# Norm and transposes of the sliding heads' outputs moved into the last projection, and a new order of the early output pieces

## The edit

The norm factor of the sliding heads is made and applied in step 20 rather than in steps 22 and 23. Their transposes and evictions are moved behind pieces 4 and 6 of group 8, in two halves that share banks 2 and 3. After the projection, early pieces stand behind steps 25, 27 and 29 (one each), 32 and 33 (one each) and 34 (two); the eighth comes after the second transposes. The splits that prepare pieces move to steps 24, 26, 28, 30 and 33, and one of the three that came behind the second evictions now comes ahead of them.

```diff
-EARLY = (25, 26, 27, 28, 31, 33)
+EARLY = {25: 1, 27: 1, 29: 1, 32: 1, 33: 1, 34: 2}
+
+SPLITS = {24: 3, 26: 4, 28: 5, 30: 6, 33: 7}
...
     if n == 1:
-        return [p, p + 1, 2 - p, 3 - p, 4, 5, 6, 7][q]
+        return [p, p + 1, p, p + 1, 4, 5, 6, 7][q]
...
@@ ScalarE, head(i)
-                if i in (19, 21):
-                    b = (i - 19) // 2
-                    out_squares(range(0, NH), b, stat[:, 4 + 2 * b:5 + 2 * b])
-                if i == 22:
+                if i == 19:
+                    for b in range(NB):
+                        out_squares(range(0, NH), b, stat[:, 4 + 2 * b:5 + 2 * b])
+                if i == 20:
                     act.wait_ge(swa_mean, 1)
                     act.activation(half_stat(0), half_stat(0), ACT.Sqrt).then_inc(swa_root, 1)
...
@@ ScalarE and VectorE, group 8 and after
+            def last_sides(j, n):
+                if j % 2:
+                    head(8 + 4 * n + j // 2)
+                elif n == 3 and j >= 4:
+                    out_phase(range(2 * j - 8, 2 * j - 4))
...
             for i in range(24, 2 * NH + 3):
                 head(i)
-                if i == 24:
-                    out_phase(range(8))
-                if i in EARLY:
-                    split(early + EARLY.index(i) + SLOTS - 1)
+                if i in SPLITS:
+                    split(early + SPLITS[i])
...
             scale_part(work, work, 2, head_factor)
+            split(early + 8)
             out_phase(range(8, KC))
-            for j in (6, 7):
-                split(early + j + SLOTS - 1)
+            for j in (9, 10):
+                split(early + j)
...
@@ VectorE, head(i)
+                if i == 20:
+                    dve.wait_ge(squares, 4)
+                    dve.tensor_scalar(half_stat(0), half_stat(0), 1.0 / D_SWA, EPS, ALU.mult, ALU.add).then_inc(swa_mean, 1)
...
-                if i == 22:
-                    dve.wait_ge(squares, 4)
-                    dve.tensor_scalar(half_stat(0), half_stat(0), 1.0 / D_SWA, EPS, ALU.mult, ALU.add).then_inc(swa_mean, 1)
-                if i == 23:
+                if i == 20:
                     dve.wait_ge(swa_root, 1)
...
@@ TensorE
                     if q == 0:
-                        pe.wait_ge(banks_free, evacuated(READER[1] - 1))
+                        pe.wait_ge(banks_free, evacuated(READER[1] - 2))
+                    if q == 2:
+                        pe.wait_ge(loT_done, KC + 4)
...
+            def last_sides(j, n):
+                if j % 2:
+                    head(8 + 4 * n + j // 2)
+                elif n == 3 and j >= 4:
+                    out_phase(range(j - 4, j - 2))
+
+            for n, g in enumerate((5, 6, 7, 8)):
+                group(g, "T", side=lambda j, n=n: last_sides(j, n))
+            pe.wait_ge(loT_done, KC + 8)
+            pe.wait_ge(banks_free, evacuated(READER[1] - 1))
+            early = 0
             for i in range(24, 2 * NH + 3):
                 head(i)
-                if i == 24:
-                    out_phase(range(4))
-                if i in EARLY:
-                    j = EARLY.index(i)
-                    out_piece(GROUP["w_out_a"][j // 4], j % 4, 0)
-            for j in (6, 7):
-                out_piece(GROUP["w_out_a"][j // 4], j % 4, 0)
+                for _ in range(EARLY.get(i, 0)):
+                    out_piece(GROUP["w_out_a"][early // 4], early % 4, 0)
+                    early += 1
             out_phase(range(4, 8))
+            out_piece(GROUP["w_out_a"][1], 3, 0)
```

More of the change, by code:

```diff
@@ L636, in k_halves @@
                                ACT.Copy).then_inc(banks_free, 1)
[L638 to L641, removed]
             def out_phase(chunks):
@@ L652, in out_phase @@
                         ins.then_inc(hiT_done, 1)
+            def last_sides(j, n):
[4 more added lines that the diff above has]
+            for n, g in enumerate((5, 6, 7, 8)):
+                dst = qbT[:, 4 * (n // 2):4 * (n // 2) + 2, :].rearrange("p a b -> p (a b)")
+                group(g, side=lambda j, n=n: last_sides(j, n),
+                      take=lambda g=g, n=n, dst=dst: k_halves(g, 4 * (n // 2)) if n % 2 else copy_out(dst, g))
             early = FIRST_PIECE[GROUP["w_out_a"][0]]
@@ L1129, in k_halves @@
                                 ).then_inc(banks_free, 1)
[L1131 to L1134, removed]
             def out_phase(chunks):
@@ L1144, in out_phase @@
                                              op0=ALU.mult, op1=ALU.subtract).then_inc(loT_done, 1)
+            def last_sides(j, n):
+                if j % 2:
+                    head(8 + 4 * n + j // 2)
+                elif n == 3 and j >= 4:
+                    out_phase(range(2 * j - 8, 2 * j - 4))
+            for n, g in enumerate((5, 6, 7, 8)):
+                dst = qbT[:, 4 * (n // 2) + 2:4 * (n // 2) + 4, :].rearrange("p a b -> p (a b)")
+                group(g, side=lambda j, n=n: last_sides(j, n),
+                      take=lambda g=g, n=n, dst=dst: k_halves(g, 4 * (n // 2) + 2) if n % 2 else copy_out(dst, g))
             early = FIRST_PIECE[GROUP["w_out_a"][0]]
@@ L1771, in _ @@
                 group(g, "tok", side=lambda j, g=g: head(4 * (g - 3) + j // 2) if j % 2 else None)
-            for n, g in enumerate((5, 6, 7, 8)):
-                group(g, "T", side=lambda j, n=n: head(8 + 4 * n + j // 2) if j % 2 else None)
             def out_phase(quads):
```

## The computation

```python
h = rmsnorm(x, pre_mix_g[l])
q_a, k_a, v_a, q_b, k_b, v_b, f_b = jnp.split(h @ w_in[l], cuts, axis=-1)
o_a = swa_sink_attention(q_a, k_a, v_a, sinks[l])        # heads 0..15 of the kernel
o_b = forgetting_attention(q_b, k_b, v_b, log_f)         # heads 16..31
o_a = rmsnorm(o_a.reshape(B, S, D_SWA), grp_swa_g[l])
o_b = rmsnorm(o_b.reshape(B, S, D_FOX), grp_fox_g[l])
mix = jnp.concatenate([o_a, o_b], axis=-1) @ w_out[l]
x = x + rmsnorm(mix, post_mix_g[l])
```

## Baseline

| | |
|---|---|
| median of 3 runs | 1687.4 us (1687.11 to 1690.27) |
| profiled execution, its own time | 1686.7 us |
| its span in the profile | 1684.6 us |
| mean granted clock of TensorE | 0.992 |
| busy: TensorE, VectorE, ScalarE | 98%, 60%, 52% |
| last projection (group 8), about | 219 to 249 us |
| steps 24 to 34 and the eight early pieces | 249 to 304 us |
| first transposes, in step 24 | 254.6 to 256.5 us |
| second transposes | 304 to 306 us |

### Profiler output for the unedited kernel

The page is one execution under the profiler, slowest core; times in us unless marked ns, Lnnn a source line. Parts: engine busy times, 40 slices in busy tenths (PEclk is TensorE's granted clock), DMA queues, the critical chain, the costliest instruction groups (busy, mean ns, idle before and its releaser), DMA issues.

```text
span 1684.6 us, 28655 instructions
## 1 busy us (share of the span) xinstructions
PE 1646.5 (98%) x11182; PEld 1502.5 (89%) x11182; DVE 1007.3 (60%) x1439; ACT 880.6 (52%) x1267; POOL 21.8 (1%) x46
## 2 busy tenths in 40 slices
PE   8999998999999999999999999989999999999996
PEld 7989997879999999999998888878998888898885
DVE  5566656556666666666664444474666455775565
ACT  6355555546555555445554444353534695655455
POOL 3000000000000000000000000010000000000000
PEclk9999998999999999999999999999999999999999
DMA  6654542454666666666665665555566547555541
GB/s 208 204 154 142 159 134 86 162 182 135 188 189 189 198 199 199 196 190 194 192 219 175 206 200 184 182 151 164 163 187 173 158 148 248 183 179 175 194 156 63
DMA packets 154575, 295.11 MB, mean 175 GB/s; under 512 B 13428, under 2 KB 15624, under 8 KB 153592
## 3 DMA queue, kind: packets, MB, share of 16 engines
q1 hardware_dynamic: 153512, 289.76, 55.7%
q0 software_dynamic: 944, 4.14, 0.7%
q10 hardware_dynamic: 32, 0.01, 0.0%
HBM read 291.51 MB, written 2.10 MB: 174 GB/s over the span
## 4 chain that ended last, share of the span: by engine, by line
PE 93%; DVE 4%; ACT 2%; issue 1%; DMA 0%; ACTq 0%; SPq 0%; DVEq 0%
PE bank L1565 29%; PE bank L1567 29%; PE bank L1566 29%; PE upper L1707 1%; PE upper L1880 1%; ACT junk L547 1%; PE upper L1724 0%; DVE hT_lo L968 0%; PE bank L1621 0%; DVE w_lo L937 0%; ACT w_hi L489 0%; DMA x_tok<-in_x 0%; PE upper L1621 0%; DVE biased L1033 0%; PE upper L1738 0%
## 5 line engine op out<-in xcount | busy, mean ns | idle before, releaser
L937 DVE TENSOR_TENSOR w_lo<-raw,w_hi 128x1024 fp32r<-128x1024 f32 (+1 forms) x548 | 654.6, 1209 | 532.5 <-ACT w_hi L489 530.7
L489 ACT ACTIVATE w_hi<-raw 128x1024 fp32r<-128x1024 f32 (+1 forms) x548 | 568.5, 1050 | 559.6 <-PE bank L1567 548.9
L1565 PE MATMUL bank<-hT_hi,w_hi 128*128 128x256 f32 x2272 | 631.7, 278 | 1.4 <-DVE hT_lo L968 1.3
L1566 PE MATMUL bank<-hT_lo,w_hi 128*128 128x256 f32 x2272 | 628.7, 277 | 0.0
L1567 PE MATMUL bank<-hT_hi,w_lo 128*128 128x256 f32 x2272 | 628.7, 277 | 0.0
L1565 PEld LDWEIGHTS bank<-hT_hi,w_hi 128*128 128x128 f32 x2272 | 426.9, 188 | 2.8 <-issue 1.7
L1566 PEld LDWEIGHTS bank<-hT_lo,w_hi 128*128 128x128 f32 x2272 | 427.4, 188 | 0.0
L1567 PEld LDWEIGHTS bank<-hT_hi,w_lo 128*128 128x128 f32 x2272 | 426.8, 188 | 0.0
L1565 PE MATMUL bank<-w_hi,hT_hi 128*128 128x512 f32 x608 | 240.0, 395 | 1.0 <-DVE w_lo L937 0.8
L1567 PE MATMUL bank<-w_hi,hT_lo 128*128 128x512 f32 x608 | 236.8, 390 | 0.0
L1566 PE MATMUL bank<-w_lo,hT_hi 128*128 128x512 f32 x608 | 236.6, 389 | 0.0
(11 more groups left out here) (370 smaller groups left out, 1199.5 us busy)
## 6 DMA issues: line engine op xcount, KB each, us to landing
raw<-in_w_in SPq DMA_DIRECT2D x180, 512.0 KB, 3.9
raw<-in_w_up SPq DMA_DIRECT2D x176, 512.0 KB, 4.5
raw<-in_w_down SPq DMA_DIRECT2D x80, 512.0 KB, 4.7
raw<-in_w_out SPq DMA_DIRECT2D x64, 512.0 KB, 4.4
raw<-in_w_xkv SPq DMA_DIRECT2D x16, 512.0 KB, 4.7
raw<-in_w_down SPq DMA_DIRECT2D x16, 256.0 KB, 3.1
raw<-in_w_xq SPq DMA_DIRECT2D x8, 512.0 KB, 3.6
raw<-in_w_xo SPq DMA_DIRECT2D x8, 512.0 KB, 4.8
```

The source lines that it names most:

```text
L489: act.activation(w_hi[:, s, at:at + n], raw[:, s, 0:n], ACT.Copy).then_inc(hi_ready, 1)
L937: dve.tensor_tensor(w_lo[:, s, at:at + n], raw[:, s, 0:n], w_hi[:, s, at:at + n].bitcast(F32), ALU.subtract).then_inc(lo_ready, 1)
L1565: pe.matmul(o, l_hi, r_hi, start=start, stop=False, skip_group_check=True)
L1566: pe.matmul(o, l_hi, r_lo, start=False, stop=False, skip_group_check=True)
```

## On the chip

Change in run time: -0.25%.

| | before | after |
|---|---|---|
| median | 1687.54 us (18 runs, 1685.05 to 1691.08) | 1683.38 us (18 runs, 1681.80 to 1685.89) |
| ratio, with its 95% interval | | 0.9975 (0.9968 to 0.9983) |
| profiled execution, its own time | 1686.7 us | 1683.36 us |
| its span | 1684.6 us | 1681.2 us |
| TensorE starts the second piece of `w_out_b` | 309.89 us | 305.58 us |

The kernel is 4.2 us faster by the medians. The last row is a mark in the trace: all the work that the change moves lies ahead of it in both kernels. It moved by 4.3 us, while the spans of the two profiled executions differ by 3.4 us. The mark also carries small differences from ahead of the change: the same head, well before the changed stretch, starts its softmax on VectorE at 206.09 us before and at 206.27 us after, so the changed stretch itself became 4.5 us shorter.

A forecast was written before the change was run, and what follows sets the result against it. TensorE sets the time while its inputs are there, so its idle time and low clock can be won: 4.9 - 1.7 = 3.2 us from waits plus 1.8 us of clock gives 5.0 us, hence 1682.4 us (1677.5 to 1686.8).

The forecast's parts named there:

- wait for the first lo parts, and its clock: Between last projection and second transposes: TensorE's 2.1 us wait for the first group's lo parts and its clock loss go, 3.3 us.
- wait for kbT: Near the last key projection's end: the 16 moved transposes, 1.9 us of TensorE, fill most of this 0.8 us wait.
- waits behind the second transposes: A piece kept for the time after the second transposes hides the 0.8 us wait for w_lo.
- waits within the heads: Heads 31 and 32 and the pairs: about 1.2 us given back, plus perhaps 0.5 us of small waits in pairs.
- low clock within the heads: Last six heads: 1.8 us added as won, their clock loss being likelier to shrink with pieces right behind the wait.
- a like clock loss: Heads 31 and 32: clock loss expected with TensorE's wait for normalised output, 3 to 4 us instead of 2.2.
- the split in step 30: Just before heads 31 and 32, which have no piece between them: TensorE waits 3 to 4 us instead of 2.2.
- The feared slower case: Two heads back to back expose each pair's softmax chain, 2 us each with clock down: 1691 us; slower by over 0.2%: 0.08.

## Looking back

### Why the prediction was nearly right, and where it wasn't

The prediction was 1682.4 us, 5.0 us faster; measured were 1683.38 us, 4.2 us faster.

**The main cause.** Moving the norm and the transposes of the sliding heads into the last projection is what makes the kernel faster. With this part alone the kernel took 1680.94 us, a ratio of 0.9964 (0.9951 to 0.9978); with the new order of pieces and splits alone it took 1687.72 us, a ratio of 0.9999 (0.9990 to 1.0008). In the kernel before, TensorE stood 2.1 us waiting for the lo parts of the transposed outputs and then ran 3.0 us of the first early piece at half clock (a granted clock of 0.50, to 263.4 us), which cost 1.5 us more. Both are gone when the transposes and evictions lie behind matmuls of the projection.

**The sum, term by term.** These are idle times of TensorE and work lost to the low clock, up to the second lower-half output piece, from the traces before and after:

| term | predicted | measured |
|---|---|---|
| wait for the first lo parts, and its clock | 3.3 us won | 2.1 + 1.5 = 3.6 us won |
| wait for kbT | most of 0.8 us won | 0.84 - 0.48 = 0.4 us won |
| waits behind the second transposes | 0.8 us won | 0.8 + 0.2 = 1.0 us won |
| waits within the heads | 1.2 + 0.5 = 1.7 us lost | (3.1 + 1.2) - 2.6 = 1.7 us lost |
| low clock within the heads | 1.8 us won | 3.2 - 2.7 = 0.5 us won |
| sum | 5.0 us won | 3.8 us won |

Between the same head ahead of the change and the start of the second piece of `w_out_b`, behind it, the stretch shrank from 103.8 to 99.3 us, by 4.5 us; 0.7 us of that is in none of these rows. That the total came out within 0.8 us of the forecast, although a term of 1.8 us was 1.3 us too large, is in part luck: two other terms were 0.5 us too low together, and 0.7 us came from no term at all.

**The step that missed** is the 1.8 us that it added because, as it put it, the clock loss of the last six heads was likelier to shrink "with pieces right behind the wait". It rested on no row, and the same paragraph had just reckoned with "a like clock loss". The low clock lasted 6.8 us both before (283.9 to 290.7 us) and after (281.1 to 287.9 us). The work that it met went from 6.4 to 5.5 us because the clock fell 1.4 us before TensorE went on after the change, and 0.4 us before it went on in the kernel before; at half clock such a stretch loses half its length. What stands right behind the wait doesn't matter: a piece runs at half clock there just as a head does. The Trainium skill, "TensorE: Matmul & The Clock Gate", "HAM oscillation — how this bites in real kernels", describes this pattern, a wait for inputs after which matmuls run cold, and reckons the loss as the throttled time times one half; the traces here agree: two matmuls of a piece start 0.43 us apart in the low-clock stretch and 0.23 us apart at full clock.

**A second, smaller miss** is the wait for kbT, the keys of the last heads. The prediction let the moved transposes fill it. They end before the projection's last piece begins, and cover nothing of it; the wait ends when VectorE has copied kbT, and this copy now starts only behind the moved evictions of lo parts. VectorE in the kernel after:

```profile
250.06 1.65 DVE L1145 SCALAR_TENSOR_TENSOR sT_lo<-bank,gains,sT_hi 128x256 fp32r<-128x256 f32 x4
251.63 0.67 DVE L1135 COPY kbT<-bank 64x512 f32<-64x512 f32 x1
252.32 0.69 DVE L1136 COPY kbT<-bank 64x512 f32<-64x512 f32 x1
```

In the kernel before, the copies started at 250.15 us behind a w_lo that had come late. So 0.4 us of the wait went instead of most of 0.8.

**What it had right.** A split is the preparation of one piece of weights: w_hi on ScalarE, then w_lo on VectorE. It said that the split in step 30 would make TensorE wait 3 to 4 us in step 32, as no piece stands between steps 30 and 32 to cover it: TensorE waited 1.2 + 2.2 = 3.4 us there. The run with this split moved to step 32, and nothing else changed, took 1677.23 us, 10.1 us under the kernel before: the waits of 3.4 us fell to 0.6 us, and the granted clock stayed at 1.00 among the heads. Its mark lies 9.7 us ahead of that of the kernel before, and 5.4 us of these had been held up by one split.

**What it didn't see.** It counted the new order of pieces as nearly neutral beside the move. By the waits the order costs: added to the move, it took away 1.0 us behind the second transposes (with the eighth piece put back ahead of them, the waits of 0.8 and 0.2 us came back, and the kernel took 1684.03 us) and added 2.0 us among the heads (2.3 us with the move alone, 4.3 us with the whole change). The mark is at 303.50 us with the move alone and at 305.58 us with the whole change. The other 1.0 us between them is low clock, 3.4 us long with the move alone and 6.8 us with the whole change, and that can't be put down to the order: with the order alone, the same waits of 1.2 and 2.2 us were followed by 3.4 us of it. By the times alone the cost isn't certain either, since the intervals of 0.9964 and 0.9975 overlap.

**The feared slower case**, 1691 us because each pair of heads in a row exposes the softmax chain, didn't come. In the pairs that have a piece behind them TensorE waited 0.4 to 0.5 us at most, and the clock held.

### What to carry to other kernels

When two engines that feed a third run in program order, ask of every piece of preparation which urgent instruction it stands in front of: here one conversion of 1.0 us on ScalarE and 1.2 us on VectorE, needed only several steps later, cost 5.4 us in the trace, because it delayed a softmax step while nothing covered TensorE. Hide evictions behind a stage in which the matmul engine has long work without them, and keep one ready piece of work for the moment right behind a set of transposes. Price a wait of TensorE of about 2 us at anything from its own length to two and a half times that, since the clock may fall behind it (2.2 us of waiting and 3.2 us of lost work in the kernel before).

### What the runs showed of the hardware that wasn't expected

- Among the heads, waits of 0.5 us left the granted clock at 1.00, and waits of 1.85 to 2.2 us were each followed by a stretch at 1.2 GHz, the lower of the two levels. Its length came in two sizes. Stretches inside it, from the kernel before, the kernel after, the order alone and the move alone:

```profile
284.00:290.50 6.50, 6.19 (x24) 5.84 (x25) 3.85 (x15) 4.12 (x18) 0.56 (x1) 0.50 0.41 116
281.50:287.50 6.00, 5.07 (x15) 4.33 (x16) 1.21 (x6) 1.45 (x6) 0.00 (x0) 0.50 0.33 124
288.50:291.50 3.00, 3.00 (x9) 2.32 (x8) 0.00 (x0) 0.00 (x0) 0.00 (x0) 0.50 0.02 5
279.75:282.75 3.00, 3.00 (x14) 2.82 (x14) 1.44 (x8) 1.70 (x8) 0.02 (x1) 0.50 0.19 70
```

  With their edges they last 6.8, 6.8, 3.4 and 3.4 us. The waits ahead of the second and the third are the same (1.2 and 2.2 us), and yet they cost 2.7 and 1.7 us of work. What sets the length these runs don't show.
- A wait of one length doesn't always bring the clock down. Near the end of the kernel, in a stage that the change doesn't touch, TensorE waits 2.37 us for mem_tok and then transposes. In the timeline of the kernel before, at full clock:

```profile
1613.27 1.09 PE L1621 MATMUL bank<-ident,mem_tok 128*128 128x128 f32 x8 [2.37 <-DVE mem_tok L991]
1614.19 1.91 PE L1621 MATMUL upper<-ident,mem_tok 128*128 128x128 f32 x16
```

  In that of the kernel after, with the same wait, the clock fell and the 16 transposes took 1.4 us longer:

```profile
1608.26 1.44 PE L1634 MATMUL bank<-ident,mem_tok 128*128 128x128 f32 x8 [2.37 <-DVE mem_tok L999]
1609.50 3.27 PE L1634 MATMUL upper<-ident,mem_tok 128*128 128x128 f32 x16
```

  Of the six traces of this study the clock fell there in four and held in two. So the clock can make a difference of 1 to 2 us between executions in a stage that no edit touched. Those with the move alone run from 1678.19 us (mean granted clock 0.996) to 1683.70 us (0.990); where in the kernel these lost it wasn't traced. A difference of 1 or 2 us is therefore read better from a mark in the trace, or from many runs, than from single times.
- The load of ScalarE's function table took 1.28 us each time in these traces. The Trainium skill, "ScalarE: Activation LUTs", "What ACT_TABLE_LOAD costs", gives 1283 ns for the load, which agrees, and about 2.66 us together with a drain. The drain doesn't show here: in the kernel before, the instruction ahead of one load ended at 246.51 us, the load ran from 246.53 us, and the next instruction started at 247.82 us, so the measurement decides. That load stood ahead of the last split in the projection, whose w_lo was the late one in front of the copies of kbT.
